# Delta-rule stage of an encoder layer: batches two and three of the block inversions move ahead of the recurrent chain

## The chip, the cores and the metric

The kernel runs on one core of a Trainium2 chip. The metric is the device time of one execution, in microseconds (us). The engines named below are TensorE (PE), VectorE (DVE), ScalarE (ACT), GpSimd (POOL) and SyncE (SP), which issues most of the transfers; each works through its own list of instructions in order and waits on semaphores for the others.

## The reference, cut to what matters

The kernel computes a whole encoder layer for 1536 tokens (one sequence of 1024, one of 512): a combined projection, attention, a gated delta rule in both directions, a gated merge, and a feed-forward part. The change lies in the delta rule alone. Per chunk and head, the reference forms a triangular matrix, inverts it, and runs a recurrent scan over the chunks:

```python
lower = jnp.where(strict, bc[..., :, None] * kk * decay, 0.0)
tinv = lax.linalg.triangular_solve(lower + eye, ...)
u = tinv @ (vc * bc[..., None])
w = tinv @ (kc * (bc * jnp.exp(gc))[..., None])
...
def step(state, xs):
    v_new = u_i - w_i @ state
    o_i = q_i @ state + qk_i @ v_new
    state = state * jnp.exp(gl_i)[..., None, None] + jnp.einsum('bhcd,bhce->bhde', k_i, v_new)
    return state, o_i
```

The scan is run once forward and once backward, with four heads of width 128 each.

## The kernel before

The kernel is a row of eight stages with a barrier between each two. The stage `deltanet` (line 919) works in chunks of 128 tokens, twelve in all (`NT`), and holds both directions (d = 0, 1) in each step.

**Making (DVE `make`, line 1290).** For each of the twelve tiles, the triangular matrices and the masked products of queries and keys are made and stored to DRAM by SP (`store_made`, line 1020).

**Inverting (DVE `invert`, line 1312).** Only the 32x32 blocks on the diagonal of the triangular matrices are inverted by elimination on DVE. There are three batches of them; a batch holds four tiles of each direction, one block per partition. A batch is 31 elimination steps of two instructions each (lines 1327 and 1329) and one turned copy (line 1332); the list `PIECES` cuts the 31 steps into six pieces, so that a batch can be run in parts. All batches share one buffer of blocks (`blk`), one of inverses (`inv`, which starts as identity blocks, copied in by POOL) and one of turned inverses (`vni`). So between two batches a round trip is needed: SP stores `inv` and `vni` to DRAM (`store_inverse`, line 1038, four transfers of 256 KB), POOL waits until they have landed (`inv_stored`) and copies the identity blocks in again (lines 1465 and 1473), and SP loads the next blocks (`load_blocks`, line 1029, two transfers of 256 KB).

**The chain (u = -1 to 11).** Step u of the loop does two things, interleaved in each engine's list: the recurrent step of chunk u (`state_products`, `solve`, `new_products` on PE; `make_z`, `make_v_new`, `update_state`, `outputs` on DVE), and the growing of the 32-blocks of chunk u+1 into the inverse of the whole 128x128 matrix (`grow_x32`, `grow_t32`, `turn`, `grow_x64`, `grow_r64` on PE; `mask_x32`, `update_t`, `mask_x64`, `finish_r` on DVE). The pass u = -1 only grows chunk 0. In PE's list of step u, `grow_x32(u+1)` stands ahead of `solve(u)`.

**What sets the order.** The lists are written by hand. SP waits for `o_mm` of step u (the last product of the recurrent step on PE) before it issues `load_step(u+2)`, four large transfers, and behind them `load_inverse(u+2)`, eight transfers of 32 KB that bring the inverted blocks; `grow_x32(u+2)` on PE waits for those. The chunks are taken in the order of the batches: chunks 0 to 3 need batch 0, chunks 4 to 7 batch 1, chunks 8 to 11 batch 2.

Batch 0 is inverted after nine tiles are made, and the last three tiles follow. Then come two pieces of batch 1. The other four pieces of batch 1 and all six of batch 2 are woven into the chain's steps 0, 1, 3, 4 and 5 (`WOVEN`, line 1380): in each of these steps one piece stands behind `mask_x32`, the next one behind `outputs`:

```python
WOVEN = {0: (1, 2), 1: (1, 4), 3: (2, 0), 4: (2, 2), 5: (2, 4)}
...
if u in WOVEN:
    invert(*WOVEN[u])
```

SP's transfers for this stand in its steps 2 and 6 (lines 1093 to 1097), and POOL's identity copy in its step 2 (line 1471).

Of the kernel before, what the change touches and what calls it, by code (L numbers as in the profile page):

```python
# [918 lines left out]
def deltanet(nc, io):  # L919
# [15 lines left out]
    def last(s):  # L935
        return any(s == base + n - 1 for base, n in SEQS)
    with ExitStack() as ctx:
# [3 lines left out]
        eye = c.sb("eye_blocks", [P, BLK * BLK])  # L941
# [18 lines left out]
        inv = c.sb("inv_blocks", [P, BLK * BLK])  # L960
# [15 lines left out]
        s = {n: c.sem(n) for n in names}  # L976
# [30 lines left out]
        with nc.Block("deltanet") as block:  # L1007
            @block.sync
            def _(sp):
# [10 lines left out]
                def store_made(t):  # L1020
                    sp.wait_ge(s["turn_done"], t + 1)
                    for b in range(NB):
                        rows = slice(b * BLK, (b + 1) * BLK)
                        sp.dma_start(io["lb_s"][t, :, b].rearrange("x c t -> c x t"),
                                     made[rows, t % 2, TURNED:LOW_F + 1, :, rows].rearrange("c x h t -> c (x h) t")).then_inc(blk_stored[t % 2], 16)
                    sp.wait_ge(s["made_done"], t + 1)
                    sp.dma_start(io["made_s"][t], made[:, t % 2, LOW_F:].rearrange("p a h t -> p (a h t)")).then_inc(made_stored[t % 2], 16)

                def load_blocks(n):

                    for u in range(2):
                        sp.wait_ge(blk_stored[u], 64 * (6 if n == 2 else 4))
                    if n:
                        sp.wait_ge(s["inv_done"], n)
                    for d, t0 in ((FWD, 4 * n), (BWD, BWD_BASE[n])):
                        sp.dma_start(blk[d * HALF:(d + 1) * HALF], io["lb_s"][t0:t0 + 4, (1 - d) * NH:(2 - d) * NH].rearrange("t h b c j -> t (h b) (c j)")).then_inc(s["blk_in"], 16)

                def store_inverse(n):
                    sp.wait_ge(s["inv_done"], n + 1)
                    for d, t0 in ((FWD, 4 * n), (BWD, BWD_BASE[n])):  # L1040
                        rows = slice(d * HALF, (d + 1) * HALF)
                        for which, src in enumerate((inv, vni) if d == FWD else (vni, inv)):
                            sp.dma_start(io["inv_s"][d, t0:t0 + 4, which * NH:(which + 1) * NH].rearrange("t h b c j -> t (h b) (c j)"), src[rows]).then_inc(s["inv_stored"], 16)
# [45 lines left out]
                load_blocks(1)  # L1089
                for t in range(9, NT):  # L1090
                    store_made(t)
                for u in range(NT):
                    if u == 2:
                        store_inverse(1)
                        load_blocks(2)
                    if u == 6:
                        store_inverse(2)
                    if u + 2 < NT:
                        load_step(u + 2)
                        load_inverse(u + 2)  # L1100
                    store_out(u)
# [182 lines left out]
            def _(dve):  # L1284
# [92 lines left out]
                        dve.wait_ge(out_stored[d][u % 2], 16 * used(u))  # L1377
                    dve.tensor_tensor(out[:, d, u % 2], q_state[:, d].rearrange("p h t -> p (h t)"), bank(d, BB), ALU.add).then_inc(e["out_done"][d], 1)

                WOVEN = {0: (1, 2), 1: (1, 4), 3: (2, 0), 4: (2, 2), 5: (2, 4)}  # L1380
                dve.wait_ge(s["level_in"], 32)
                dve.wait_ge(s["neg_done"], 1)
                for t in range(9):
# [2 lines left out]
                    invert(0, piece)  # L1386
                for t in range(9, NT):
                    make(t)
                for piece in range(2):
                    invert(1, piece)  # L1390
                for u in range(-1, NT):
                    now, after = u >= 0, u + 1 < NT
                    for d in range(2):
                        if now:
                            make_z(d, u)
                    for d in range(2):
                        if after:
                            mask_x32(d, u + 1)
                    if u in WOVEN:
                        invert(*WOVEN[u])  # L1400
                    for d in range(2):
                        if now:
                            make_v_new(d, u)
                    for d in range(2):
                        if after:
                            update_t(d, u + 1)
                    for d in range(2):
                        if now and not last(u):
                            update_state(d, u)
                    for d in range(2):  # L1410
                        if now:
                            outputs(d, u)
                    if u in WOVEN:
                        n, piece = WOVEN[u]
                        invert(n, piece + 1)
                    for d in range(2):
                        if after:
                            mask_x64(d, u + 1)
                    for d in range(2):
                        if after:  # L1420
                            finish_r(d, u + 1)

            @block.gpsimd
            def _(pool):
                pool.memset(ones[:], 1.0).then_inc(s["set_done"], 1)
                pool.wait_ge(s["const_in"], 32)
                pool.wait_ge(s["g_split"], 2)

                def gate_hi(t):
                    for d in range(2):  # L1430
                        if t >= 2:
                            pool.wait_ge(s["gates_mm"], 2 * (t - 2) + d + 1)
                        incl = along(masks[:, d, 0], 1, NH)
                        pool.tensor_tensor(gi_hi[:, t % 2, d], incl, along(f32(g_hi[:, t, d * NH:(d + 1) * NH]), 2, P), ALU.mult).then_inc(s["gi_hi_done"], 1)
                        if d == FWD:
                            pool.tensor_tensor(gi_lo[:, t % 2, d], incl, along(f32(g_lo[:, t, 0:NH]), 2, P), ALU.mult).then_inc(s["gi_lo_pool"], 1)

                def decay_keys(d, u):
                    if not last(u):
                        pool.wait_ge(pack_in[d][u % 2], 16 * (used(u) + 1))  # L1440
                        k = pack[:, d, u % 2, K_TOK].rearrange("p (h t) -> p h t", h=NH)
                        pool.tensor_tensor(k, k, along(exps[:, d, TAIL, tile_of(d, u)], 2, P), ALU.mult).then_inc(e["k_dec_done"][d], 1)

                def scale_state(d, u):
                    if not last(u):
                        pool.wait_ge(e["qs_mm"][d], u + 1)
                        pool.tensor_tensor(state[:, d], state[:, d], along(exps[:, d, TOTAL, tile_of(d, u)], 2, P), ALU.mult).then_inc(e["state_scaled"][d], 1)

                def clear(d, u):

                    pool.wait_ge(e["x64_mm"][d], u + 1)
                    pool.memset(side(inv_in[:, d, u % 2, 0], d, BLK), 0.0).then_inc(e["cleared"][d], 1)
                for t in range(3):
                    gate_hi(t)
                pool.memset(inv_in[:], 0.0).then_inc(s["set_done"], 1)
                pool.memset(x_last[:], 0.0).then_inc(s["set_done"], 1)
                for d in range(2):
                    pool.memset(state[:, d], 0.0).then_inc(e["state_ready"][d], 1)
                for t in range(3, NT):
                    gate_hi(t)  # L1460
                    if t == 8:
                        pool.wait_ge(s["level_in"], 32)
                        pool.tensor_copy(inv[:], eye[:]).then_inc(s["eye_done"], 1)
                pool.wait_ge(s["inv_stored"], 64)
                pool.tensor_copy(inv[:], eye[:]).then_inc(s["eye_done"], 1)
                pool.wait_ge(s["sums_exp"], 1)
                for u in range(-1, NT):
                    if u >= 0:
                        for d in range(2):
                            scale_state(d, u)  # L1470
                    if u == 2:
                        pool.wait_ge(s["inv_stored"], 128)
                        pool.tensor_copy(inv[:], eye[:]).then_inc(s["eye_done"], 1)
                    if u + 1 < NT:
                        for d in range(2):
                            decay_keys(d, u + 1)
                        for d in range(2):
                            if u + 1 == SEQS[1][0]:

                                pool.wait_ge(e["qs_mm"][d], u + 1)  # L1480
                                pool.memset(state[:, d], 0.0).then_inc(e["state_ready"][d], 1)
                        for d in range(2):
                            if u + 3 < NT:
                                clear(d, u + 1)
# [770 lines left out]
```

## Time and profile before

| What | us |
|---|---|
| Median of three runs | 3022.36 (3017.39 to 3023.51) |
| The profiled execution, own time | 3021.88 |
| Its span, first to last instruction | 3020.1 |
| PE busy in the span | 2634.0 (87%) |
| DVE busy in the span | 1051.6 (35%) |
| The chain's steps 0 to 11, from the DVE timeline | 1261.0 to 1531.0 |

Start times count from the first instruction of the span. In a timeline, a row gives the start, the time from the first start to the last end of the merged instructions, the engine, the line, the operation, the tiles written and read, the shape, and the number of instructions; square brackets hold the idle time of that engine just before, and what ended it. "SPq" rows are the issuing of transfers, not their landing.

### The profile page before, as it was taken

To read this page: it belongs to the slowest core of one execution; us is meant where nothing else is said; L and a number is where in the kernel's file an instruction comes from. 1 tells how busy PE (TensorE), PEld (TensorE's weight loads), DVE (VectorE), ACT (ScalarE), POOL (GpSimd) and SP (SyncE) were. 2 spreads that over 40 slices of the span, in tenths; PEclk is the share of its full clock that TensorE was granted. 3 is DMA by queue.
4 is the path that set the end of the run, shared out by engine and by line. 5 is a ranking of instruction groups with operands and counts; after the bars stand their busy time and mean duration, and the time that the engine had idled before them with its cause. 6 is when DMAs were issued, how large, how long until landed. Compare 5 with 4: busy or idle time off the path is not lost. (4 is left out here: it accounts for less than half of the span.)

```text
span 3020.1 us, 34341 instructions
## 1 busy us (share of the span) xinstructions
PE 2634.0 (87%) x12816; PEld 2208.5 (73%) x12816; DVE 1051.6 (35%) x1491; ACT 812.2 (27%) x1229; POOL 590.7 (20%) x528
## 2 busy tenths in 40 slices
PE   7999999995579973488858979699999969998998
PEld 5888888874457763488847868588888858887887
DVE  4055400005668866455464333200000023224332
ACT  4022210004567852011120033311111133213221
POOL 3122221216600032121133123212122100000000
PEclk9999999997789987688868989899999989999999
DMA  4222322218832337354545455432232244336442
GB/s 139 78 70 80 101 80 76 87 50 279 299 148 96 134 105 252 109 172 154 194 158 175 145 193 180 171 87 80 76 87 73 76 154 159 111 108 223 170 154 101
DMA packets 339931, 406.59 MB, mean 135 GB/s; under 512 B 53048, under 2 KB 272120, under 8 KB 333704
## 3 DMA queue, kind: packets, MB, share of 16 engines
q1 hardware_dynamic: 248248, 318.78, 32.4%
q10 hardware_dynamic: 91600, 86.71, 8.4%
q8 instruction: 51, 0.84, 0.1%
q14 instruction: 32, 0.26, 0.0%
HBM read 268.40 MB, written 137.04 MB: 134 GB/s over the span
## 5 line engine op out<-in xcount | busy, mean ns | idle before, releaser
L2176 DVE TENSOR_TENSOR hid_lo<-ff_raw,hid_hi 128x1024 fp32r<-128x1024 f32 x96 | 113.9, 1223 | 839.0 <-ACT hid_hi L2140 838.9
L2086 PE MATMUL y_ps<-w_hi,hid_hi 128*128 128x512 f32 x768 | 302.2, 393 | 31.3 <-DVE w_lo L2170 19.3
L2086 PE MATMUL y_ps<-w_lo,hid_hi 128*128 128x512 f32 x768 | 301.0, 392 | 0.0
L2086 PE MATMUL y_ps<-w_hi,hid_lo 128*128 128x512 f32 x768 | 300.7, 392 | 0.0
L115 PE MATMUL proj_ps<-ht_hi,win_hi 128*128 128x512 f32 x888 | 249.3, 389 | 0.0
L115 PE MATMUL proj_ps<-ht_lo,win_hi 128*128 128x512 f32 x888 | 249.3, 389 | 0.0
L115 PE MATMUL proj_ps<-ht_hi,win_lo 128*128 128x512 f32 x888 | 249.3, 389 | 0.0
L115 PE MATMUL ff_ps<-ffx_hi,w_hi 128*128 128x512 f32 x768 | 217.1, 391 | 17.2 <-DVE ffx_lo L1955 17.2
L115 PE MATMUL ff_ps<-ffx_lo,w_hi 128*128 128x512 f32 x768 | 216.3, 390 | 0.0
L115 PE MATMUL ff_ps<-ffx_hi,w_lo 128*128 128x512 f32 x768 | 216.3, 390 | 0.0
L2140 ACT ACTIVATE hid_hi<-ff_raw 128x1024 fp32r<-128x1024 f32 x96 | 97.3, 1053 | 357.9 <-PE y_ps L2086 332.2
L2086 PEld LDWEIGHTS y_ps<-w_hi,hid_hi 128*128 128x128 f32 x768 | 145.6, 190 | 64.5 <-DVE w_lo L2170 20.6
L115 PEld LDWEIGHTS proj_ps<-ht_hi,win_hi 128*128 128x128 f32 x888 | 166.7, 188 | 34.6
L115 PEld LDWEIGHTS proj_ps<-ht_lo,win_hi 128*128 128x128 f32 x888 | 166.7, 188 | 34.6
L115 PEld LDWEIGHTS proj_ps<-ht_hi,win_lo 128*128 128x128 f32 x888 | 166.7, 188 | 34.6
L115 PEld LDWEIGHTS ff_ps<-ffx_hi,w_hi 128*128 128x128 f32 x768 | 144.8, 189 | 47.6 <-issue 17.5
L2086 PEld LDWEIGHTS y_ps<-w_lo,hid_hi 128*128 128x128 f32 x768 | 145.7, 190 | 30.2
L2086 PEld LDWEIGHTS y_ps<-w_hi,hid_lo 128*128 128x128 f32 x768 | 145.6, 190 | 30.3
L115 PEld LDWEIGHTS ff_ps<-ffx_lo,w_hi 128*128 128x128 f32 x768 | 144.7, 188 | 30.2
L115 PEld LDWEIGHTS ff_ps<-ffx_hi,w_lo 128*128 128x128 f32 x768 | 144.6, 188 | 30.1
L1942 ACT ACTIVATE ff_stage<-ff_ps 128x1536 f32<-128x1536 f32 x32 | 46.6, 1458 | 421.4 <-PE ff_ps L115 421.4
L246 POOL CAST win_hi<-win_raw 128x1024 fp32r<-128x1024 f32 x39 | 43.4, 1113 | 453.5 <-PE proj_ps L115 166.5
(248 smaller groups left out, 4328.0 us busy)
## 6 DMA issues: line engine op xcount, KB each, us to landing
ff_raw<-s_hid_s SPq DMA_DIRECT2D x96, 512.0 KB, 4.8
pack_in<-s_dn_s SPq DMA_DIRECT2D x24, 1024.0 KB, 6.9
s_hid_s<-ff_stage ACTq DMA_DIRECT2D x32, 768.0 KB, 4.3
win_raw<-in_w_in SPq DMA_DIRECT2D x39, 512.0 KB, 3.8
w_raw<-in_w_ff_in SPq DMA_DIRECT2D x32, 512.0 KB, 5.2
ff_raw<-in_w_ff_out SPq DMA_DIRECT2D x32, 512.0 KB, 5.1
s_dn_s<-dn_pack SPq DMA_DIRECT2D x12, 1280.0 KB, 6.3
s_gate_s<-proj_stage ACTq DMA_DIRECT2D x16, 768.0 KB, 3.2
```

Of the source, the lines that this page charges most:

```text
L115: mm = pe.matmul(bank, ops[wi], ops[xi], start=(k == 0 and first == 0), stop=(k == n_k - 1 and first == 2))
L246: pool.tensor_copy(whi[:, u], raw[:, u]).then_inc(w_hi[u], 1)
L1942: act.activation(stage[:, u], acc[:, u].rearrange("p g t -> p (g t)"), ACT.Relu).then_inc(acc_used[u], 1)
L2086: mm = pe.matmul(acc[:, bank(u, t)], x[:, (t if opens(t) else kh), k], y[:, w], start=w == 0 and first == 0, stop=w == KF - 1 and first == 2)
L2140: act.activation(hhi[:, t if opens(t) else kh, part * HK:(part + 1) * HK].rearrange("p k j -> p (k j)"), raw[:, r], ACT.Copy).then_inc(s[" ...
L2176: dve.tensor_tensor(hlo[:, b, ks].rearrange("p k j -> p (k j)"), raw[:, r], f32(hhi[:, b, ks]).rearrange("p k j -> p (k j)"), ALU.subtract ...
```

## The change

The change rewrites three lists. DVE runs all six pieces of batch 1 and then all six of batch 2 ahead of the chain, and the table `WOVEN` with its two places in the step goes. SP issues `store_inverse(1)`, `load_blocks(2)` and `store_inverse(2)` ahead of its loop. POOL waits for the stored inverses of batch 1 and copies the identity blocks in ahead of its loop. The number of instructions of each kind stays the same.

```diff
                 for t in range(9, NT):
                     store_made(t)
+                store_inverse(1)
+                load_blocks(2)
+                store_inverse(2)
                 for u in range(NT):
-                    if u == 2:
-                        store_inverse(1)
-                        load_blocks(2)
-                    if u == 6:
-                        store_inverse(2)
                     if u + 2 < NT:
                         load_step(u + 2)
                         load_inverse(u + 2)
...
-                WOVEN = {0: (1, 2), 1: (1, 4), 3: (2, 0), 4: (2, 2), 5: (2, 4)}
...
                 for t in range(9, NT):
                     make(t)
-                for piece in range(2):
-                    invert(1, piece)
+                for n in (1, 2):
+                    for piece in range(len(PIECES)):
+                        invert(n, piece)
                 for u in range(-1, NT):
...
-                    if u in WOVEN:
-                        invert(*WOVEN[u])
...
-                    if u in WOVEN:
-                        n, piece = WOVEN[u]
-                        invert(n, piece + 1)
...
                 pool.wait_ge(s["sums_exp"], 1)
+                pool.wait_ge(s["inv_stored"], 128)
+                pool.tensor_copy(inv[:], eye[:]).then_inc(s["eye_done"], 1)
                 for u in range(-1, NT):
                     if u >= 0:
                         for d in range(2):
                             scale_state(d, u)
-                    if u == 2:
-                        pool.wait_ge(s["inv_stored"], 128)
-                        pool.tensor_copy(inv[:], eye[:]).then_inc(s["eye_done"], 1)
```

## Rows read from the trace of the kernel before

**Rows 1.** The page: the span, and the busy time of each engine.

```profile
span 3020.1 us, 34341 instructions
PE 2634.0 (87%) x12816; PEld 2208.5 (73%) x12816; DVE 1051.6 (35%) x1491; ACT 812.2 (27%) x1229; POOL 590.7 (20%) x528
```

**Rows 2.** Windows, steps 0 to 10: length, busy us (instructions), PEclk, DMA share, GB/s.

```profile
1261.00:1286.80 25.80, 21.50 (x154) 21.26 (x154) 16.39 (x39) 3.37 (x10) 4.70 (x6) 0.83 0.45 153
1286.80:1316.40 29.60, 22.39 (x154) 22.14 (x154) 19.17 (x50) 3.37 (x10) 4.70 (x6) 0.79 0.43 142
1316.40:1334.70 18.30, 18.30 (x154) 18.30 (x154) 9.57 (x22) 3.37 (x10) 5.73 (x7) 0.93 0.51 185
1334.70:1363.40 28.70, 22.61 (x153) 22.31 (x153) 14.93 (x42) 3.37 (x10) 4.70 (x6) 0.76 0.62 204
1363.40:1389.20 25.80, 21.51 (x154) 21.26 (x153) 16.41 (x38) 3.37 (x10) 4.70 (x6) 0.83 0.41 143
1389.20:1418.80 29.60, 22.36 (x154) 22.12 (x153) 19.16 (x49) 3.37 (x10) 4.70 (x6) 0.79 0.45 153
1418.80:1437.10 18.30, 18.30 (x154) 18.30 (x154) 9.59 (x22) 3.37 (x10) 3.74 (x5) 0.93 0.44 160
1437.10:1458.30 21.20, 18.53 (x139) 18.34 (x138) 8.40 (x21) 3.37 (x10) 2.59 (x5) 0.84 0.51 167
1458.30:1478.00 19.70, 17.18 (x154) 16.99 (x153) 9.58 (x22) 3.37 (x10) 4.70 (x6) 1.00 0.64 222
1478.00:1501.00 23.00, 20.32 (x154) 20.13 (x154) 9.60 (x23) 3.37 (x10) 4.07 (x4) 0.85 0.51 170
1501.00:1523.80 22.80, 20.40 (x154) 20.21 (x153) 9.58 (x22) 3.37 (x10) 2.08 (x2) 0.85 0.31 106
```

**Rows 3.** Timeline of DVE: batch 0, start of batch 1, first `mask_x32` of the chain.

```profile
1177.46 0.19 DVE L1327 TENSOR_TENSOR inv_product<-low_blocks,inv_blocks 128x31 f32<-128x31 f32 x1 [13.57 <-DMA low_blocks<-s_lb_s]
...
1201.71 2.14 DVE L1301 SCALAR_TENSOR_TENSOR made<-dn_ps,bg,decay 128x128 f32<-128x128 f32 x8
...
1239.94 0.17 DVE L1327 TENSOR_TENSOR inv_product<-low_blocks,inv_blocks 128x31 f32<-128x31 f32 x1
...
1246.56 0.75 DVE L1336 TENSOR_TENSOR x_m<-dn_ps,level_masks 128x256 f32<-128x256 f32 x2
```

**Rows 4.** Timeline of SP's queue: stores of batches 0 and 1, and what follows them.

```profile
1201.90 0.55 SPq L1043 DMA_DIRECT2D s_inv_s<-inv_blocks  x1
...
1215.89 7.71 SPq L1066 DMA_DIRECT2D inv_in<-s_inv_s  x16
...
1311.18 0.56 SPq L1043 DMA_DIRECT2D s_inv_s<-inv_blocks  x1
...
1316.38 2.45 SPq L1036 DMA_DIRECT2D low_blocks<-s_lb_s  x2
```

**Rows 5.** Timeline of POOL: the identity copy for batch 2.

```profile
1326.14 1.04 POOL L1473 COPY inv_blocks<-eye_blocks 128x1024 f32<-128x1024 f32 x1 [4.61 <-DMA s_inv_s<-inv_blocks]
```

**Rows 6.** Windows, columns as in rows 2: stores of batch 1, then the next blocks.

```profile
1319.00:1323.00 4.00, 4.00 (x37) 4.00 (x37) 1.98 (x6) 1.37 (x5) 1.21 (x2) 0.98 0.26 107
...
1327.00:1328.00 1.00, 1.00 (x12) 1.00 (x11) 0.40 (x1) 0.00 (x0) 1.00 (x2) 1.00 0.26 106
```

**Rows 7.** Timeline of PE: `grow_x32` in steps 3, 7, 8, 9 and 10.

```profile
1340.77 3.68 PE L1114 MATMUL dn_ps<-inv_in,made_in 128*128 128x64 f32 x16 [3.40 <-DMA inv_in<-s_inv_s]
...
1442.47 3.68 PE L1114 MATMUL dn_ps<-inv_in,made_in 128*128 128x64 f32 x16 [2.67 <-DMA inv_in<-s_inv_s]
...
1463.45 2.00 PE L1114 MATMUL dn_ps<-inv_in,made_in 128*128 128x64 f32 x16 [2.52 <-DMA inv_in<-s_inv_s]
...
1483.35 3.67 PE L1114 MATMUL dn_ps<-inv_in,made_in 128*128 128x64 f32 x16 [2.68 <-DMA inv_in<-s_inv_s]
...
1506.03 2.94 PE L1114 MATMUL dn_ps<-inv_in,made_in 128*128 128x64 f32 x16 [2.40 <-DMA inv_in<-s_inv_s]
```

**Rows 8.** Timeline of SP's queue: first load of `load_step(9)`, and `load_inverse(9)`.

```profile
1452.05 0.34 SPq L1051 DMA_DIRECT2D pack_in<-s_dn_s  x1
...
1454.18 7.67 SPq L1066 DMA_DIRECT2D inv_in<-s_inv_s  x8
```

## The prediction, on record before the result

> **What bounds the kernel now.** I read the page first: PE is busy for 87% of the span, DVE for 35% [rows 1]. Over the whole kernel PE is the bound, but the change touches one stage, and there the bound has to be read anew. So next came the timeline of DVE in that stage, which gave the borders of the chain's steps, and then one window per step [rows 2]. The reader is to see three kinds of step in it. Steps 2 and 6 take 18.3 us, all of it PE. Steps 0, 1, 3, 4 and 5, which carry pieces of inversion, take 25.8 to 29.6 us; DVE has 5.4 to 9.6 us more work there than the 9.6 us of a plain step, and PE stands still for 4.3 to 7.2 us of them, or goes on at a lower clock. Steps 7 to 10 are plain too, and yet three of them take 21.2 to 23.0 us and one 19.7. What they wait for stands in the timeline of PE: in each of them, and in step 3, `grow_x32` waits 2.4 to 3.4 us for the transfer of the inverted blocks [rows 7]. That transfer can't come sooner: SP issues it behind `load_step`, which waits for the last product of the step before. From the first of these loads, at 1452.05, to the `grow_x32` that needs them, at 1463.45, it is 11.4 us [rows 7, 8], of which the issuing of the eight inverse transfers alone is 7.7 [rows 8].
>
> Steps 2 and 6 show no such wait because each follows a step with woven pieces: the second piece stood on DVE while SP's loads ran. **So the woven work is not pure loss; a part of it lies beside transfers that somebody waits for in a plain step.** This is what the sum has to weigh.
>
> A second thing is seen in the same rows. In four of the five waits the 16 small matmuls after it take 2.94 to 3.68 us, in one 2.00 [rows 7], and the windows with the long ones have a mean granted clock of 0.76 to 0.85, that with the short ones 1.00 [rows 2]: after the wait PE mostly goes on at the lower of its two levels, 1.2 GHz and not 2.4. Step 8, at full clock, takes 19.7 us; steps 9 and 10, which fall back, 23.0 and 22.8 [rows 2].
>
> **The change, part by part.** It changes the order of three engines' lists; counts stay as they are.
>
> *Ahead of the chain: DVE.* Before, batch 1 begins at 1239.94, and two pieces later, at 1246.56, the chain begins [rows 3]: 6.6 us. A whole batch, from its first instruction to the start of the next work on DVE, is 1201.71 − 1177.46 = 24.25 us [rows 3]. So batch 1 ends at 1239.94 + 24.25 = 1264.2, 17.6 us later than the chain began.
>
> *Ahead of the chain: the round trip.* Batch 2 can't follow at once, since it uses the same buffers. Its cover before was the chain; now DVE has nothing between, and all of the chain's DVE work stands queued behind it, with PE, ACT and SP waiting for that. From the first store to the point where all four have landed it was 1215.89 − 1201.90 = 14.0 us for batch 0, and 1326.14 − 1311.18 = 15.0 us for batch 1 [rows 4, 5]. I take 14.0, the one with less other traffic. The identity copy is 1.04 us [rows 5], which gives 1279.2 as the earliest start. The new blocks may be later. SP issues their load some 5 us after the first store [rows 4]. While the stores and then this load run, the transfers keep at a DMA share of 0.26, about four of the sixteen engines, and 107 GB/s, long past the landing of the stores [rows 6]. So I let the load follow the stores on the same engines: two times 256 KB, 0.52 MB, at 107 GB/s is 4.9 us, and batch 2 begins at 1264.2 + 14.0 + 4.9 = 1283.1. The wait is 18.9 us. Were the load to run beside the stores on other engines, the copy would be the last, at 1279.2, and the sum 3.9 us less. The Trainium skill bears on the choice ("DMA: Bandwidth & Descriptors", section on why a DMA increments its semaphore by 16): a transfer issued from SP takes as many engines, up to 16, as divide the slowest dimension of both its sides, and the lowest-numbered ones. Stores and block loads both have four tiles as the slowest dimension in DRAM, so by that rule they share the same four engines, and the trace's 0.26 agrees; no row shows which engines they are. As the high end I take 15.0 for the stores, 4.9 for the load and another 2.45, the load's time of issue [rows 4]: 1286.6.
>
> *Ahead of the chain: batch 2.* Another 24.25 us. The first `mask_x32` comes at 1283.1 + 24.25 = 1307.3, not 1246.56. **The chain starts 60.8 us later** (17.6 + 18.9 + 24.25), with 56.9 and 64.3 as ends.
>
> *What else is moved.* SP's `store_inverse(1)`, `load_blocks(2)` and `store_inverse(2)` now stand ahead of its steps; SP's next own issue waits for the end of step 0's products, and step 0 begins 14.4 us after the first `mask_x32` (1261.0 against 1246.56), as long as four stores need to land. Cost nothing; with that cover gone it would be their issue time, some 5 us once. POOL now holds `decay_keys(0)` and `clear(0)` behind its wait and copy, until 1279.2; both are needed in or near step 0, 28 us later or more: nothing. In step 2, POOL's wait for the stores and SP's issues go away; step 2 was all PE [rows 2], so that gives nothing back. PE's and ACT's lists don't change.
>
> *In the chain.* Steps 0 to 6 sum up to 176.1 us before [rows 2]. After, step 0 has its blocks loaded long ago; I take 18.3 as in steps 2 and 6. Steps 1 to 6 are now all plain steps after a plain step, so the load wait of rows 7 is late next in each. Four waits in five fell back in clock: (4 × 22.9 + 19.7) / 5 = 22.3 us a step. That makes 18.3 + 6 × 22.3 = 152.1, **24.0 us less**. Ends: 19.7 in each gives a gain of 39.6. At the other end stands step 3, 28.7 us with 5.4 us more of DVE than step 9 [rows 2], so 23.3 without it, and a gain of 18.0. Steps 7 to 10 already are of this kind and stay; the pass u = -1 and step 11 stay too.
>
> *Sum.* +60.8 − 24.0 = +36.8 us. The profiled execution took 3021.9 us (span 3020.1); the median is 3022.4, 0.5 above, so the sum holds for it too: about **3059 us**.
>
> **The rivals.** A change of 0.2%, 6 us, is about what a measurement of this kernel can tell from none.
>
> *A, the forecast:* the load wait is in each plain step, and PE mostly falls back in it. With half of the waits falling back and the earliest start: 18.3 + 6 × 21.3 = 146.1, a gain of 30.0, 56.9 − 30.0 = +27, 3049 us. With the late start and 23.3 a step: 64.3 − 18.0 = +46, 3068 us. Chance 0.74.
>
> *B, the clock holds.* Without the longer pauses that the woven pieces made in PE's work, PE stays at the upper level through the short load waits, as in step 8. Steps 1 to 6 take 19.7: 60.8 − 39.6 = +21, 3043 us; if steps 9 and 10 hold it too, 6.4 less, 3037. For it: step 8. Against: steps 9 and 10 follow plain steps without any longer pause and fell back. Chance 0.18.
>
> *C, not slower: the load wait vanishes.* Steps 0 to 10 sum up to 262.8 us; to make good 60.8 they must average 18.4 or less. Step 8 without its wait of 2.52 would be 17.2; eleven such steps are 189.2, and 60.8 − 73.6 = −13, 3009 us. Place: `grow_x32` behind SP's loads. It decides as soon as the wait is below 1.2 us a step at full clock. For it: steps 2 and 6, with 18.3. Against: these two stand behind woven steps, and all five steps that follow a plain one show the wait; the 11.4 us from products to landed blocks hold no DVE piece that could go. Chance 0.05, of which 0.03 falls within 6 us.
>
> *D, slower still.* The round trip is longer than its ends, or PE stays at the lower level beyond one wait: `grow_x32` there costs 3.68 for 2.00 [rows 7], and a wait and half a step more of that is some 4 us a step, 24 in six: +61, 3083 us. Against: in steps 9 and 10 the clock is back within the step. Chance 0.03.
>
> That the change does nothing of what it says is excluded: DVE works in order, so the 42 us of inversion stand in front of the chain.
>
> **How the numbers follow.** A is likeliest, and its middle is the time. The range takes in A to its high end and a little, and the upper part of B: 3040 to 3070. Slower by over 0.2%: A, B and D, 0.95. Within: 0.03. Faster: 0.02.
>
> **What would show it right or wrong.** In the profile after: batch 1 on DVE without a break for some 24 us; then an idle DVE of about 19 us, ended by the load of the blocks and not by POOL's copy (if by POOL, the wait should be near 15); batch 2 without a break; the first `mask_x32` near 1307. Step 0 near 18; steps 1 to 6 each with a load wait of 2.4 to 3.4 us ahead of `grow_x32`, and a mean clock near 0.85 in most. It would be wrong if those windows show a clock of 1.00 (then B), or no wait (C), or if the idle time between the batches is under 10 us.

## The result, and the profile after

The changed kernel takes 3057.77 us (median of 4 runs, 3054.63 to 3062.18) against 3021.35 us for the kernel before beside it. The ratio is 1.0123, 95% interval [1.0103, 1.0143]: it is **slower by 1.2%**, some 36 us. Forecast were 3059 us and +36.8.

The page of the profile after [rows 1]: the busy times have hardly moved, the span has.

```profile
span 3060.4 us, 34341 instructions
...
PE 2625.2 (86%) x12816; PEld 2199.2 (72%) x12816; DVE 1050.6 (34%) x1491; ACT 812.9 (27%) x1229; POOL 590.2 (19%) x528
```

The timeline of DVE after, at the same places as [rows 3]: start of batch 1, its turned copy, start of batch 2, first `mask_x32`. (Line numbers are a few lower than before, since lines went.)

```profile
1242.79 0.17 DVE L1325 TENSOR_TENSOR inv_product<-low_blocks,inv_blocks 128x31 f32<-128x31 f32 x1
...
1266.12 1.03 DVE L1330 COPY inv_turned<-inv_blocks 128x1024 f32<-128x1024 f32 x1
1286.61 0.19 DVE L1325 TENSOR_TENSOR inv_product<-low_blocks,inv_blocks 128x31 f32<-128x31 f32 x1 [19.45 <-DMA low_blocks<-s_lb_s]
...
1310.86 0.73 DVE L1334 TENSOR_TENSOR x_m<-dn_ps,level_masks 128x256 f32<-128x256 f32 x2
```

The chain now begins 68.1 us after the start of batch 1 (1310.86 − 1242.79), before 6.6. DVE stands idle for 19.45 us between the batches, and it is the load of the new blocks that ends this, not the identity copy. That copy comes five microseconds earlier, in the timelines of SP's queue and of POOL after [rows 4, 5]:

```profile
1267.18 0.55 SPq L1043 DMA_DIRECT2D s_inv_s<-inv_blocks  x1
...
1272.03 3.13 SPq L1036 DMA_DIRECT2D low_blocks<-s_lb_s  x2
```
```profile
1281.73 1.04 POOL L1461 COPY inv_blocks<-eye_blocks 128x1024 f32<-128x1024 f32 x1 [61.96 <-DMA s_inv_s<-inv_blocks]
```

Stores and load are both under way from 1272.03 to the copy; a window of that time (columns as in [rows 2]) has the same share as [rows 6]. The load lands 14.6 us after its first issue. Both fit a load that takes its turn on the engines of the stores, and not one that runs on four others beside them:

```profile
1277.00:1281.70 4.70, 0.00 (x0) 0.00 (x0) 0.00 (x0) 0.00 (x0) 0.00 (x0) 0.50 0.26 102
```

The windows of steps 0 to 10 after, columns as in [rows 2]:

```profile
1325.20:1342.30 17.10, 17.10 (x155) 17.10 (x154) 9.58 (x22) 3.36 (x10) 4.70 (x6) 0.99 0.34 123
1342.30:1363.40 21.10, 18.92 (x155) 18.73 (x154) 9.59 (x23) 3.37 (x10) 4.70 (x6) 0.92 0.57 188
1363.40:1383.70 20.30, 18.77 (x154) 18.58 (x153) 9.59 (x22) 3.37 (x10) 4.70 (x6) 0.92 0.58 194
1383.70:1407.20 23.50, 20.47 (x155) 20.28 (x154) 9.59 (x22) 3.37 (x10) 4.70 (x6) 0.85 0.50 166
1407.20:1428.90 21.70, 18.88 (x155) 18.69 (x154) 9.59 (x22) 3.37 (x10) 4.70 (x6) 0.92 0.54 187
1428.90:1452.10 23.20, 20.51 (x155) 20.32 (x154) 9.58 (x22) 3.37 (x10) 4.70 (x6) 0.85 0.50 168
1452.10:1472.40 20.30, 18.83 (x154) 18.64 (x153) 9.58 (x22) 3.37 (x10) 3.75 (x5) 0.92 0.59 199
1472.40:1494.00 21.60, 18.67 (x138) 18.48 (x138) 8.39 (x20) 3.37 (x10) 2.59 (x5) 0.84 0.50 163
1494.00:1516.80 22.80, 20.50 (x155) 20.31 (x154) 9.58 (x22) 3.37 (x10) 4.70 (x6) 0.85 0.56 192
1516.80:1538.30 21.50, 18.90 (x154) 18.71 (x154) 9.59 (x22) 3.37 (x10) 4.07 (x4) 0.92 0.54 181
1538.30:1561.10 22.80, 20.55 (x155) 20.36 (x155) 9.63 (x23) 3.37 (x10) 2.08 (x2) 0.85 0.32 106
```

Step 0 is all PE; every step behind it is longer than its PE work and has a clock below 1.00. Steps 0 to 6 sum up to 147.2 us, before 176.1 [rows 2]. What each of steps 1 to 10 waits for stands in the table of waits after (total, times, longest), and two of the ten waits, with what follows the first of them, in the timeline of PE [rows 7]:

```profile
PE dn_ps L1112 <- DMA inv_in<-s_inv_s: 23.8, 10, 3.0
```
```profile
1367.56 2.00 PE L1112 MATMUL dn_ps<-inv_in,made_in 128*128 128x64 f32 x16 [1.53 <-DMA inv_in<-s_inv_s]
1369.40 3.36 PE L1112 MATMUL dn_ps<-pack_in,r_inv 128*128 128x128 f32 x16
...
1389.44 2.95 PE L1112 MATMUL dn_ps<-inv_in,made_in 128*128 128x64 f32 x16 [3.03 <-DMA inv_in<-s_inv_s]
```

In the first of the two steps the 16 matmuls behind the wait still take 2.00 us, and only the group after them is slow: 3.36 us, where run 6 below, at full clock, has 2.00 for it.

The two profiled spans differ by 40.3 us: 2.8 lie ahead of batch 1 (1242.79 against 1239.94), +61.4 in the later start of the chain, −28.9 in steps 0 to 6, +1.9 in the rest of the chain, and 3.1 behind the stage. The first and last of these are no part of the change; the profiled execution was the longest of the four. The stage alone gives +34.4.

### The profile page after: what moved, and what is told of

It reads as the page before. It is cut to its first block and busy times, and to the rows that moved or that the text cites. A ratio compares the mean times of both kernels' runs of the same rounds, so it can differ in the third digit from the quotient of the medians.

```text
span 3060.4 us, 34341 instructions
## 1 busy us (share of the span) xinstructions
PE 2625.2 (86%) x12816; PEld 2199.2 (72%) x12816; DVE 1050.6 (34%) x1491; ACT 812.9 (27%) x1229; POOL 590.2 (19%) x528
## 5 line engine op out<-in xcount | busy, mean ns | idle before, releaser
L2078 PE MATMUL y_ps<-w_hi,hid_hi 128*128 128x512 f32 x768 | 302.3, 394 | 31.3 <-DVE w_lo L2162 20.1
```

What stands on the lines that cost most here:

```text
L2078: mm = pe.matmul(acc[:, bank(u, t)], x[:, (t if opens(t) else kh), k], y[:, w], start=w == 0 and first == 0, stop=w == KF - 1 and first == 2)
```

## The experiments

All ratios are against the kernel before, run beside them. The changed kernel's is 1.0123. Steps are measured from one `make_z` to the next.

**1. Two sets of buffers.** Every use of the three buffers takes the set `n % 2`, so batch 2's blocks are loaded while batch 1 runs:

```diff
-        blk = c.sb("low_blocks", [P, BLK * BLK])
+        blk = c.sb("low_blocks", [P, 2, BLK * BLK])
...
-                    if n:
-                        sp.wait_ge(s["inv_done"], n)
+                    if n == 2:
+                        sp.wait_ge(s["inv_done"], 1)
+                        sp.wait_ge(s["blk_in"], 64)
...
+                load_blocks(2)
                 store_inverse(1)
-                load_blocks(2)
```

> The changed kernel with two sets of the inversion's buffers (blocks, inverses, turned inverses), so that batch 2 neither waits for the stores of batch 1 nor for new identity blocks, and its blocks are loaded while batch 1 runs. My theory (the exposed round trip is a term of its own, 19.5 us of idle DVE between the batches in the changed kernel's profile): that wait goes to under 1 us, batch 2 follows at once, the chain's steps stay as they are (20 to 24 us), and the time falls by 18 to 20 us, to some 3038 us. Rival (the wait only moves, to the first steps of the chain, since what the chain loads is still on its way): the idle time between the batches goes, but the time falls by under 8 us and steps 0 to 2 get longer.

Measured: 3036.07 us, ratio 1.0042 [1.0029, 1.0055]. The timeline of DVE in this run, end of batch 1 and start of batch 2:

```profile
1264.83 1.03 DVE L1333 COPY inv_turned<-inv_blocks 128x1024 f32<-128x1024 f32 x1
1265.70 0.18 DVE L1328 TENSOR_TENSOR inv_product<-low_blocks,inv_blocks 128x31 f32<-128x31 f32 x1
```

The wait is gone and the steps nearly keep their length (239 us for steps 0 to 10, after 236). Some 22 us of the change's 36 go with the round trip (24 by the two ratios): it is a term of its own. That is a little more than the 18 to 20 expected and than the 19.45 us of the wait; the single runs of each of the two kernels scatter by 8 to 10 us.

**2. The inverted blocks first.** SP issues `load_inverse(u+2)` ahead of `load_step(u+2)`:

```diff
-                        load_step(u + 2)
                         load_inverse(u + 2)
+                        load_step(u + 2)
```

> The changed kernel with one edit in SP's list: in each step the eight loads of the inverted blocks for chunk u+2 are issued ahead of the four large loads of that chunk, so they no longer wait for the last product of step u. My theory (in a plain step PE waits for the inverted blocks because they are issued behind that product, and falls back in clock after the wait): the ten waits of 1.5 to 3.0 us ahead of the growing of the next chunk go or shrink to under 1 us, the clock of steps 1 to 10 is 0.95 or more, these steps take 17.2 to 18.5 us and not 21.9 on average, and the time falls by 30 to 45 us, to some 3020 us. Rival (the transfers themselves are the limit, the order only decides which comes last): PE now waits 1.5 to 3 us for the made matrices at the same place, and the time falls by under 12 us.

Measured: 3025.35 us, ratio 1.0017 [1.0006, 1.0028]; steps 0 to 10 in sum 211.9 us. Both theories got a part: the time fell by 32 us, as the first had it, but the steps are longer than its 17.2 to 18.5 us. No wait for inverted blocks is left, yet most full steps still take 19.9 to 20.7 us, as the timeline of PE in one of them shows:

```profile
1357.54 1.00 PE L1112 MATMUL dn_ps<-inv_in,made_in 128*128 128x64 f32 x8
1359.64 1.08 PE L1112 MATMUL dn_ps<-inv_in,made_in 128*128 128x64 f32 x8 [1.10 <-issue]
```

The growing of the first direction goes through, the second stands 1.1 us (0.8 to 1.9 in the ten steps) for something that the trace doesn't name. I took it to be the second direction's made matrix; run 6 tests that.

**3 and 4. PE kept busy in the wait.** Added matmuls whose results nobody reads, ahead of `grow_x32`, in steps 1 to 10; 20 of them, then 10:

```diff
+                    if now and after and u:
+                        for _ in range(20):
+                            pe.matmul(bank(0, BD)[:, 4 * HALF:5 * HALF], ident[:], ident[:, 0:HALF], start=True, stop=True)
```

> The changed kernel with 20 added matmuls (128x64, into columns that nobody reads) on PE in each of steps 1 to 10, right ahead of the growing of the next chunk; they add work and keep PE busy for about 2.2 us of its load wait, which itself stays. My theory (most of the price of the load wait is the clock that falls after it): the steps' clock is 0.97 or more, steps that took 21.5 to 23.5 us take 19.5 to 20.5, and the time falls by 12 to 25 us, to some 3040 us, although work is added. Rival (the clock falls for another reason than PE standing still there): clock and steps as in the changed kernel, the time unchanged within 6 us or longer by up to 10.

Measured: 3053.11 us, ratio 1.0102 [1.0087, 1.0117]: the time hardly moved, as the rival had it, but not for its reason. The clock was held, as two windows of a step's length show (columns as before):

```profile
1385.80:1407.20 21.40, 21.40 (x194) 21.40 (x193) 9.57 (x23) 3.35 (x11) 4.67 (x7) 1.00 0.55 182
1407.20:1428.60 21.40, 21.40 (x194) 21.40 (x193) 9.57 (x23) 3.35 (x11) 4.67 (x7) 1.00 0.56 188
```

The 20 had taken 4.58 us, not 2.2, and ate what the clock gave back. With ten:

> As the run with 20 added matmuls on PE, but with 10. Twenty took 4.58 us, twice what I had reckoned, and more than the wait that they fill; the clock then stood at 1.00 and each full step took 21.42 us, which is a step without any load wait, 17.1, plus the added work less its overlap. Ten take 2.3 us, about the wait itself. My theory (the clock falls because PE stands still there, and the fall is half of the load wait's price): clock 0.97 or more in nearly all steps, full steps at 19.2 to 20 us where the changed kernel has 20.3 to 23.5, steps 0 to 10 in sum 212 to 218 us against 235.8, the time 3034 to 3041 us. Rival (the steps with the long filler were only shorter in wait, and the clock is worth little): clock as in the changed kernel, and the time above 3048 us.

Measured: 3044.03 us, ratio 1.0075 [1.0055, 1.0095]; 220.1 us for steps 0 to 10 (1542.59 − 1322.45). The timeline of PE in one step:

```profile
1421.15 2.34 PE L1210 MATMUL dn_ps<-ident_d 128*128 128x64 f32 x20
1423.90 2.00 PE L1112 MATMUL dn_ps<-inv_in,made_in 128*128 128x64 f32 x16 [0.41 <-DMA inv_in<-s_inv_s]
```

Nine of the eleven steps have a clock of 0.97 or more, and the seven full steps among 1 to 10 that keep it at 1.00 take 19.2 to 20.1 us. It is 3 to 10 us short of the forecast: two steps still lost the clock (21.7 and 24.5 us). So the theory stands in its kind, with a smaller yield: a kernel with 100 added matmuls is some 14 us faster than without them, and that is the clock.

**5. Rows over a whole batch.** The four tiles of a batch lie inside, so 64 rows of a store or load are one run:

```diff
-"lb_s": (NT, 2 * NH, P // BLK, BLK, BLK), "inv_s": (2, NT, 2 * NH, P // BLK, BLK, BLK),
+"lb_s": (3, 2 * NH, 4, P // BLK, BLK, BLK), "inv_s": (2, 3, 2 * NH, 4, P // BLK, BLK, BLK),
```

> The changed kernel with another order of the scratch tensors in DRAM: the four tiles of a batch lie inside, behind the heads, so that a store of inverses or a load of blocks is one run of 64 rows and no longer four groups of 16. Same bytes, same number of transfers. My theory (the round trip is long because these transfers run on about four of the sixteen engines, at 107 GB/s): the DMA share rises well above 0.26 while they run, the stores land some 7 us after the first issue and not 14.5, the idle DVE between the batches falls from 19.5 to 8 to 11 us; the first batch's stores, which stand in SP's queue ahead of the stores of tiles 9 to 11, shorten the 26.6 us wait of the making of tile 11 by about 7 us more; the time falls by 14 to 20 us, to some 3041 us. By the Trainium skill (DMA: Bandwidth & Descriptors, the section on why a DMA increments its semaphore by 16), 64 rows would take all sixteen engines. Rival (the write to DRAM and its receipt are what takes long, whatever the engines): the share stays near 0.26 or the landing near 14 us, and the time falls by under 4 us.

Measured: 3026.41 us, ratio 1.0012 [1.0003, 1.0021], 31 us below the changed kernel, more than forecast. Two windows of this run while the stores of batch 1 and the next blocks are under way (before: [rows 6]), and the timeline of DVE:

```profile
1248.00:1254.00 6.00, 0.00 (x0) 0.00 (x0) 0.64 (x1) 0.00 (x0) 0.00 (x0) 0.50 0.70 165
1252.70:1255.30 2.60, 0.00 (x0) 0.00 (x0) 0.00 (x0) 0.00 (x0) 0.02 (x1) 0.50 0.98 277
```
```profile
1173.21 0.19 DVE L1325 TENSOR_TENSOR inv_product<-low_blocks,inv_blocks 128x31 f32<-128x31 f32 x1 [6.57 <-DMA low_blocks<-s_lb_s]
...
1220.38 2.16 DVE L1299 SCALAR_TENSOR_TENSOR made<-dn_ps,bg,decay 128x128 f32<-128x128 f32 x8 [15.13 <-DMA s_made_s<-made]
...
1257.14 0.23 DVE L1325 TENSOR_TENSOR inv_product<-low_blocks,inv_blocks 128x31 f32<-128x31 f32 x1 [8.50 <-DMA low_blocks<-s_lb_s]
```

The share goes from 0.26 to 0.70, and to 0.98 in the later of the two windows; POOL's copy now starts 6.6 us after the first store and not 14.6 (1255.28 − 1248.67, after 1281.73 − 1267.18). Three waits shrink: between the batches from 19.5 to 8.5 us, ahead of tile 11 from 26.6 to 15.1, and, which I had not reckoned, ahead of batch 0 from 14.3 to 6.6. The slow transfers were a matter of how many engines they ran on, and the rival is out. By the rule of the Trainium skill named in the forecast (DMA: Bandwidth & Descriptors, why a DMA increments its semaphore by 16) it would be all sixteen; a mean share of 0.98 in the second window agrees.

**6. Made matrices first.** Inverted blocks, then the made matrices of both directions, then the packs (the other two of the four large loads, needed a step later); `load_step` is split in two for this:

```diff
-                        load_step(u + 2)
                         load_inverse(u + 2)
+                        load_made(u + 2)
+                        load_pack(u + 2)
```

> The changed kernel with SP's loads of a step in another order: the inverted blocks ahead of everything, then the made matrices of both directions, which the growing of the next chunk also needs, and the large packs, needed a step later, at the end. With the inverses alone moved ahead, PE still waited 1.1 to 1.9 us for something ahead of the second direction's growing, and I take it to be the made matrix of that direction, which landed behind two packs. My theory (the wait is a matter of order; all of it can be hidden): no wait over 0.4 us there, clock 1.00, full steps at 17.1 to 17.5 us, steps 0 to 10 in sum 188 to 194 us against 235.8 in the changed kernel and 211.9 with the inverses alone moved; the time 3008 to 3016 us. Rival (the transfers' volume is the limit): the packs become late, PE waits 1 to 2 us for them at the head of the step, and the time stays above 3020 us.

Measured: 3002.46 us, ratio 0.9939 [0.9918, 0.9959], below the kernel before and 5.5 us under the range expected. Windows of the run, steps 0 to 10 with the beginning of 11, and then one step:

```profile
1317.60:1504.00 186.40, 186.40 (x1673) 186.40 (x1673) 105.36 (x244) 37.83 (x114) 45.87 (x58) 1.00 0.69 216
1334.60:1351.50 16.90, 16.90 (x154) 16.90 (x153) 9.56 (x22) 3.37 (x10) 4.74 (x6) 1.00 0.76 258
```

PE is busy without a gap; a full step is 16.95 us and the clock 1.00 throughout. The wait was one of order alone. From 235.8 us to 184.7 it is 51 us for eleven steps; the waits themselves are 23.8 us in the table after, and PE's busy time in these steps falls from 212.1 to 184.7, so the clock that fell with the waits was the larger half.

**7. The same loads with the woven kernel.** The edit of run 6 on the kernel before.

> The kernel before, woven pieces and all, with the loads in the order of the run made first. My theory (the woven pieces covered the load wait; where nobody waits for the loads, they cover nothing): steps 0, 1, 4 and 5 stay at 25 to 30 us, step 3 falls from 28.7 to 24 to 26, steps 7 to 10 from 86.7 to 67 to 70 us in sum; the time falls by 20 to 26 us, to some 2999 us. The same change of place of the inversions is then worth only some +10 us (against the run made first on the changed kernel), not +36. Rival (the woven steps too are bound by their loads): they fall as well, and the time is under 2990 us.

Measured: 2994.73 us, ratio 0.9905 [0.9883, 0.9927]. Windows of a woven and of a plain step:

```profile
1259.00:1284.40 25.40, 21.41 (x153) 21.16 (x152) 16.45 (x38) 3.37 (x10) 4.70 (x6) 0.81 0.39 126
1459.80:1476.70 16.90, 16.90 (x154) 16.90 (x153) 9.54 (x22) 3.37 (x10) 4.16 (x4) 1.00 0.77 253
```

Steps 0, 1, 4 and 5 stay at 25.5 to 29.4 us, step 3 falls to 23.4, and the plain steps 8 to 10 come down to 16.95; the fall of 28 us is 2 more than expected. The change of place costs some 8 us here (3002.46 − 2994.73), not 36.

**8. Half of the change.** Batch 1 whole ahead of the chain, batch 2 woven as before:

```diff
-                WOVEN = {0: (1, 2), 1: (1, 4), 3: (2, 0), 4: (2, 2), 5: (2, 4)}
+                WOVEN = {3: (2, 0), 4: (2, 2), 5: (2, 4)}
...
-                for piece in range(2):
+                for piece in range(len(PIECES)):
                     invert(1, piece)
```

> Half of the change: all of batch 1 is inverted ahead of the chain, batch 2 stays woven in steps 3, 4 and 5, so the round trip between the batches has steps 0 to 2 as its cover. My theory (the round trip and the load waits that lose their cover make the change slow, term by term): the chain starts 17.6 us later, steps 0 to 2 take 59 to 63 us in sum and not 73.8, steps 3 to 11 stay; the time is 3 to 9 us above the kernel before, some 3028 us. Rival (inversions are equally dear in or ahead of the chain, and only the wait between the batches cost): within 2 us of the kernel before.

Measured: 3019.85 us, ratio 0.9994 [0.9984, 1.0004]. A miss in size: no difference, as the rival had it. The chain starts 17.6 us later as reckoned. Windows of steps 0 to 2:

```profile
1275.50:1292.50 17.00, 17.00 (x154) 17.00 (x154) 9.61 (x23) 3.38 (x10) 4.70 (x6) 1.00 0.47 173
1292.50:1313.80 21.30, 18.82 (x154) 18.63 (x153) 9.58 (x22) 3.37 (x10) 4.70 (x6) 0.92 0.54 182
1313.80:1334.40 20.60, 18.90 (x155) 18.71 (x155) 9.64 (x23) 3.37 (x10) 5.69 (x7) 0.92 0.57 196
```

These are 58.9 us, before 73.7, a gain of 14.8 where I had taken 11 to 15; the pass u = -1 gave another 3.5 in the profiled execution, of which more below. So batch 1's half of the change costs next to nothing, 17.6 against 14.8 us, and most of the 36 us is batch 2's: 19.5 + 24.2 us ahead of the chain, against 13.7 us gained in steps 3 to 6 (102.4 before [rows 2], 88.7 after).

**9 to 12. All three together, against the woven kernel with the same loads.** Run 9 has the edits of runs 1, 5 and 6 on the changed kernel, run 10 those of 5 and 6 on the kernel before.

> The changed kernel with all three: two sets of buffers for the inversion, scratch tensors with rows that run over a whole batch, and the loads in the order of the run made first. My theory (the three terms are separate and add up: the round trip between the batches, the transfers on few engines ahead of the chain, the load wait in the chain): no idle DVE between the batches, full steps at 17.1 to 17.5 us, and a time of 2965 to 2978 us, which is below the kernel before by 1.4% or more. Rival (the terms overlap, as another wait takes their place ahead of the chain): over 2985 us.

Measured: 2965.12 us, ratio 0.9809 [0.9789, 0.9829].

> The kernel before, woven pieces and all, with the loads in the order of the run made first and with scratch tensors whose rows run over a whole batch: the kernel that the run with all three has to beat for the place of the inversions to count. My theory (few engines cost the kernel before two waits ahead of its chain, 7 us at the first blocks and 11 us ahead of the making of tile 11; the woven steps keep their 18 to 29 us): 2972 to 2980 us, that is 7 to 15 us above the run with all three; the inversions ahead of the chain are then the better place, once their round trip and the load wait are gone. Rival (the woven pieces are as good a place, and only the transfers counted): within 5 us of the run with all three, or below it.

Measured: 2972.14 us, ratio 0.9848 [0.9828, 0.9869]. Since these were two occasions, both were run once more side by side:

> The run with all three once more, now beside the woven kernel with the same loads and scratch tensors, on one chip: the two were run on different occasions, and their intervals against the kernel before touch. My theory (with the load wait and the short rows gone, the inversions are better placed ahead of the chain, with two sets of buffers): 0.2 to 0.5% below the woven one, 2962 to 2972 us. Rival (the difference between the two was that of the occasions): within 0.2% of each other.

> The woven kernel with the loads in the order of the run made first and with rows that run over a whole batch, beside the run with all three on one chip. My theory: 0.2 to 0.5% above it, 2970 to 2980 us. Rival: within 0.2% of it.

Measured: 2963.61 us, ratio 0.9806 [0.9786, 0.9825], and 2976.69 us, ratio 0.9843 [0.9825, 0.9861]. The median of the kernel with all inversions ahead is 7 us lower on the first occasion and 13 on the second, and its steps 0 to 10 take 184.7 us against 235.8, for a chain that starts 42 us later in its stage: 9 us net. The intervals against the kernel before touch at 0.9825; but on both occasions the order was the same, and side by side the slowest run with all inversions ahead, 2969.99, lies below the fastest woven one, 2974.18. This is the fastest version of the study, 1.9% below the kernel before.

## Why the prediction was right

The time came out 1 us from the forecast, and case A held. Point by point:

- *Later start of the chain, 60.8 us:* 61.4. Its idle part, 18.9, was 19.45, ended by the load of the blocks as argued. Run 5 shows that the few engines were the reason; that stores and load share the same ones fits the share of 0.26 with both under way, but no row names the engines. Run 1 shows that the wait didn't move elsewhere when it went.
- *Steps 0 to 6, 24.0 us less:* 28.9. This term was sized too small by 5 us. Step 0 took 17.1, not 18.3, for its clock is 0.99, where steps 2 and 6 had 0.93. Steps 1 to 6 took 21.7 on average, not 22.3; their waits were 1.5 to 3.0 us, where 2.4 to 3.4 were forecast, and four of the six have a clock of 0.92 and only two the forecast 0.85. I had priced each wait as either falling back (22.9) or holding the clock (19.7), by the windows of steps 8 to 10; after, no step of 1 to 10 has 1.00, and half of them have 0.92, a price between the two (20.3 to 21.7 us).
- *Steps 7 to 10 stay:* +1.9 us, the same clock falling at other places.
- *SP's and POOL's moved pieces cost nothing:* POOL is through with its copy at 1282.8, 28 us ahead of the chain; nothing in the trace waits for SP's stores of batch 2.
- *Rival B* (the clock holds): no window of steps 1 to 10 bears it out. That the clock was the larger part of a load wait's price is shown by runs 3, 4 and 6.
- *Rival C* (the wait vanishes): it didn't, but its price was about right: when run 6 takes the wait away, the steps average 16.8 us, under the 18.4 at which it was to turn the sign, and the time is 3002, priced at 3009.
- *"That transfer can't come sooner":* this step of the prediction is wrong as a reason. It held only for the order of SP's list: run 2 issues the inverted blocks ahead of the large loads, and no wait for them is left. It did not touch the forecast, since the change left that order as it was.

The two errors of the sum, +0.6 ahead of the chain and −4.9 within it, were met by +1.9 in steps 7 to 10, and the rest lies in what the runs scatter; that the median lands within 1 us is partly luck.

## What to carry to other kernels

Work woven into a loop can hide a wait that only a plain iteration shows: before moving it out, read what a plain iteration waits for, and price it with the clock that falls behind the wait. When such a wait is one of order in a transfer queue, put first what is needed first; here that was worth 51 us of the 236 that steps 0 to 10 take in the changed kernel, and 28 of 263 in the kernel before. What moved work costs hangs on these waits: +36 us as changed, +8 with the loads reordered in both kernels, and 7 to 13 us faster than the woven kernel with all three edits. A batch that reuses its only buffer pays a store and load round trip as soon as nothing stands between two batches.

## What the runs showed that I had not expected

The pass u = -1, the same instructions on PE after the same 65 us of standing still, takes 14.4 us in some runs and 10.4 in others. The timelines of PE after, and then in run 6, from its second group of growing on:

```profile
1311.31 3.68 PE L1112 MATMUL dn_ps<-x_m,inv_in 128*128 128x64 f32 x16 [64.72 <-DVE x_m L1334]
1314.78 1.91 PE L1164 MATMUL dn_ps<-ident_d,inv_in 128*128 128x128 f32 x8
1316.49 3.52 PE L1112 MATMUL dn_ps<-inv_in,made_in 128*128 128x64 f32 x16
```
```profile
1307.68 3.67 PE L1125 MATMUL dn_ps<-x_m,inv_in 128*128 128x64 f32 x16 [64.77 <-DVE x_m L1347]
1311.15 1.91 PE L1177 MATMUL dn_ps<-ident_d,inv_in 128*128 128x128 f32 x8
1312.86 2.00 PE L1125 MATMUL dn_ps<-inv_in,made_in 128*128 128x64 f32 x16
```

In the one the 16 matmuls of the third line still run at the lower level, 3.52 us, in the other at the upper, 2.00. The edits alone don't decide this: runs 9 and 11 are one and the same kernel, and the same row of their timelines is

```profile
1277.83 3.51 PE L1128 MATMUL dn_ps<-inv_in,made_in 128*128 128x64 f32 x16
```
```profile
1276.36 2.04 PE L1128 MATMUL dn_ps<-inv_in,made_in 128*128 128x64 f32 x16
```

with passes of 14.4 and 10.4 us. So some 4 us of what the profiles of runs 2, 5, 6, 7 and 11 gained, and the 3.5 of run 8, need not be the work of their edits. How often either length comes in the runs that make up the medians is not on record; it may be a part of why runs 6 to 8 came out lower than expected. What decides it stays open.

Open too is why the eight inverse loads of a step, 256 KB in all, hold SP's queue for 7.7 us, while the four large ones ahead of them are issued within 2.1 [rows 8]; the prediction reckoned with this time, and no run tests where it comes from.
